# Four expert gathers under way at most, and a top-k in 18 parts between the products

**Profiler page.** How to read it: one execution, slowest core, us unless ns; L and a number is a source line. 1 busy time by engine, 2 the same in 40 slices (tenths; PEclk the granted TensorE clock), 3 DMA queues, 4 the chain that set the end, 5 groups by cost and what they waited for, 6 DMA issues and landing times.

```text
span 1331.4 us, 11906 instructions
## 1 busy us (share of the span) xinstructions
PE 1079.7 (81%) x3339; PEld 555.6 (42%) x3339; DVE 640.5 (48%) x1463; ACT 271.7 (20%) x741; POOL 548.3 (41%) x653
## 2 busy tenths in 40 slices
PE   2899998899667777767867767767779999999998
PEld 2758665784222222222322222222225545564463
DVE  3535565556656466565475575565442151202430
ACT  3012231122102011110112211020102343116130
POOL 1400001066766666766676766666662001000000
PEclk9999999999999899899999988889999988899879
DMA  9985544399999899999999999999999334034300
GB/s 347 289 303 194 185 179 154 129 333 355 355 353 386 334 349 369 387 339 351 392 358 347 388 351 351 354 372 367 370 371 360 128 127 151 0 104 139 112 0 32
DMA packets 121589, 361.66 MB, mean 272 GB/s; under 512 B 13416, under 2 KB 16240, under 8 KB 121424
## 3 DMA queue, kind: packets, MB, share of 16 engines
q0 software_dynamic: 76000, 276.39, 55.6%
q1 hardware_dynamic: 42768, 82.97, 17.4%
q10 hardware_dynamic: 2784, 1.88, 0.5%
HBM read 360.15 MB, written 1.05 MB: 271 GB/s over the span
## 4 chain that ended last, share of the span: by engine, by line
PE 40%; issue 18%; POOL 13%; DMA 9%; DVE 8%; ACT 5%; another core or an unknown queue 4%; POOLq 1%; DVEq 1%; ACTq 0%
PE bank L1140 14%; POOL wring L712 12%; PE bank L1150 8%; DMA wring<-in_peer_u,small 5%; PE bank L1331 5%; DMA wring<-in_peer_v,small 4%; PE bank L1131 3%; DVE wring L1809 3%; PE bank L1197 2%; PE bank L1211 1%; DVE R L1572 1%; PE bank L1485 1%; DMA xrow<-in_x 1%; PE bank L1484 1%
## 5 line engine op out<-in xcount | busy, mean ns | idle before, releaser
L1331 PE MATMUL bank<-wring,hT 128*128 128x512 f32 x1024 | 521.3, 641 | 190.7 <-DMA wring<-in_peer_v,small 118.5
L1331 PEld LDWEIGHTS bank<-wring,hT 128*128 128x128 f32 x1024 | 185.8, 198 | 525.8 <-issue 505.6
L1809 DVE CUSTOM_DVE_ANT_0 wring<-wring,bank 128x1024 f32<-128x1024 f32 x256 | 305.1, 1219 | 196.2 <-DMA wring<-in_peer_u,small 172.4
L712 POOL DMA_INDIRECT wring<-in_peer_v,small x256 | 243.1, 950 | 137.6 <-issue 70.9
L712 POOL DMA_INDIRECT wring<-in_peer_u,small x256 | 244.9, 957 | 98.7 <-issue 80.9
L1140 PE MATMUL bank<-wring,hT 128*128 128x512 f32 (+1 forms) x448 | 196.7, 597 | 0.0
L750 POOL TENSOR_SCALAR small<-small 128x2 f32<-128x2 f32 (+3 forms) x16 | 3.1, 194 | 385.9 <-ACTq L822 222.2
L1140 PEld LDWEIGHTS bank<-wring,hT 128*128 128x128 f32 x448 | 85.7, 194 | 103.0 <-issue 103.0
L928 ACT ACTIVATE small<-small 128x8 f32<-128x8 f32 x32 | 6.7, 209 | 545.6 <-issue 375.3
L1150 PE MATMUL bank<-hT,wring 128*128 128x256 f32 x448 | 102.2, 389 | 0.9 <-DVE hT L1589 0.9
L1150 PEld LDWEIGHTS bank<-hT,wring 128*128 128x128 f32 x448 | 86.5, 195 | 15.5 <-issue 3.6
(11 more groups left out here) (251 smaller groups left out, 907.8 us busy)
## 6 DMA issues: line engine op xcount, KB each, us to landing
wring<-in_w_in SPq DMA_DIRECT2D x14, 2048.0 KB, 8.9
wring<-in_ada_w SPq DMA_DIRECT2D x8, 2048.0 KB, 11.1
wring<-in_w_out SPq DMA_DIRECT2D x6, 2048.0 KB, 10.9
wring<-in_ada_w SPq DMA_DIRECT2D x8, 1024.0 KB, 16.4
wring<-in_peer_wq SPq DMA_DIRECT2D x4, 2048.0 KB, 12.0
wring<-in_peer_u,small POOLq DMA_INDIRECT x256
wring<-in_peer_v,small POOLq DMA_INDIRECT x256
wring<-in_w_in SPq DMA_DIRECT2D x2, 1792.0 KB, 14.4
```

What stands on the lines that cost most here:

```text
L712: pool.indirect_dma_start(dst, None, table, bass.IndirectOffsetOnAxis(index, 0)).then_inc(landed, 16)
L1331: last = pe.matmul(pb[half][:, :], diag[:, b * GROUP + s, :], vgat[:, s, half * 512:(half + 1) * 512], start=False, stop=False, skip_group ...
L1809: dve.tensor_tensor_reduce(urow[:, s, :], urow[:, s, :], h_psum(t), 1.0, 0.0, ALU.mult, ALU.add, a8[:, b, s:s + 1]).then_inc(u_free, 1)
```

**Old kernel.**

| what | value |
|---|---|
| median of 3 runs | 1322.14 us |
| the profiled execution's own time | 1333.26 us |
| its span | 1331.4 us |
| mean granted TensorE clock | 0.951 |
| queue of the gathers (q0) | 76000 packets, 276.39 MB, 55.6% of 16 engines |
| GpSimd, `u` gathers L712 | x256, 244.9 us busy, 957 ns each |
| GpSimd, `v` gathers L712 | x256, 243.1 us busy, 950 ns each |
| VectorE, products L1809 | x256, 305.1 us busy, 1219 ns each, 196.2 us idle before them |
| TensorE, products L1331 | x1024, 521.3 us busy, 641 ns each, 190.7 us idle before them |
| VectorE, MAX8 L1739 | x48, 13.0 us busy, 35.7 us idle before them, 34.7 of it remote |

**Reference program.**

```python
def peer(h, wq, subkeys, u_tab, v_tab):
    # h: 256 tokens x 1024; 8 heads; two halves of a query, 128 keys each
    ...  # scores of both halves, 16 best of each, 16 best of the 16 x 16 sums
    # ids = 128 * i1 + i2; gates = softmax of the 16 best sums
    ...
    # a = gelu(sum over d of u_tab[ids] * h) * gates
    # y = sum over the 128 chosen experts of a * v_tab[ids]
...
x = x + g2 * peer(h2, peer_wq[l], peer_subkeys[l], peer_u[l], peer_v[l])
```

**Modification.** Before a gather, GpSimd also waits for the landing of the gather of the same table two slots back, which is the fourth gather back while `u` and `v` alternate. It reads the indices from `ids` directly, without copies. Its loop over the pieces is written out. VectorE's choice of the next piece's experts is cut in 18 parts, each put after one product. The multiplication by the gates of a group is put after the first or second product of the next group. The end of the first token tile is put between products of the next piece, and ScalarE's norms of it likewise.

```diff
-            def stage_ids(dst, n):
-                wait_alone(pool)
-                chain.link(pool.tensor_copy(dst, ids[:, bass.ds(n * GROUP, GROUP)] if not isinstance(n, int)
...
-            def u_rows(n, s, b, first=False):
-                if not first:
+            IN_FLIGHT = 4
+
+            def u_rows(n, s, first=False):
+                if first:
+                    if s >= IN_FLIGHT:
+                        pool.wait_ge(u_landed[s - IN_FLIGHT], 16)
+                else:
+                    two_back(u_landed, n, s)
                     pool.wait_ge(u_free, (n - 1) * GROUP + s + 1)
-                gather(urow[:, s, :], peer_u[0], idu[:, b, s:s + 1], u_landed[s])
+                i = n * GROUP + s
+                gather(urow[:, s, :], peer_u[0], ids[:, i:i + 1], u_landed[s])
+
+            def two_back(landed, n, s):
+
+                back = n * GROUP + s - IN_FLIGHT // 2
+                if back >= 0:
+                    pool.wait_ge(landed[back % GROUP], 16 * (back // GROUP + 1))
+
+            def v_rows(n, s):
+                two_back(v_landed, n, s)
+                if n > 0:
                     pool.wait_ge(v_free, (n - 1) * GROUP + s + 1)
...
-            piece(0, 0, first=True)
-            with pool.Fori(1, PIECES - 1) as k:
-                chain.loop(k - 1, 2 * GPP)
-                piece(k * GPP, k)
-                chain.end_loop(PIECES - 2)
-            piece(NG - GPP, PIECES - 1, last=True)
+                u_rows(0, s, first=True)
+            for k in range(PIECES):
+                piece(k)
...
-            def piece(k, t, next_piece, first=False):
-
-
-                steps = {0: [best_halves], 1: [best_pairs], 2: [experts_and_gates]}
-                if first:
-                    steps = {1: [best_halves], 2: [best_pairs, experts_and_gates]}
+            def piece(k, t, next_piece, first=False, finish=None):
+
+
                 for b in range(GPP):
-                    peer_group(k * GPP + b, b % 2, t)
...
+                    n = k * GPP + b
+                    for s in range(GROUP):
+                        product(n, b % 2, s, t)
+                        if s == (0 if first and b == 1 else 1) and not (first and b == 0):
+                            weights(n - 1, (b + 1) % 2)
+                        if next_piece:
+                            i = b * GROUP + s - (GROUP if first else 0)
...
+                            if 0 <= i < 16:
+                                choose(k + 1, i)
+                            if i == (15 if first else 16):
+                                choose(k + 1, 16)
+                            elif i == 20:
+                                choose(k + 1, 17)
+                        if finish is not None and s in (5, 7):
+                            finish(b, s)
...
```

More of the change, by code:

```diff
@@ L493, in program @@
         w8 = small[:, 144:160].rearrange("p (b s) -> p b s", b=2)
-        idu = small[:, 160:176].bitcast(U32).rearrange("p (b s) -> p b s", b=2)
-        idv = small[:, 176:192].bitcast(U32).rearrange("p (b s) -> p b s", b=2)
         decay = small[:, 192:200].rearrange("p (a c) -> p a c", a=2)
@@ L712, in gather @@
                 pool.indirect_dma_start(dst, None, table, bass.IndirectOffsetOnAxis(index, 0)).then_inc(landed, 16)
-            def stage_ids(dst, n):
-                wait_alone(pool)
-                chain.link(pool.tensor_copy(dst, ids[:, bass.ds(n * GROUP, GROUP)] if not isinstance(n, int)
-                                            else ids[:, n * GROUP:(n + 1) * GROUP]))
-            def u_rows(n, s, b, first=False):
-                if not first:
-                    pool.wait_ge(u_free, (n - 1) * GROUP + s + 1)
-                gather(urow[:, s, :], peer_u[0], idu[:, b, s:s + 1], u_landed[s])
@@ L724, in v_rows @@
-            def v_rows(n, s, b, first=False):
-                if not first:
-                    pool.wait_ge(v_free, (n - 1) * GROUP + s + 1)
[L727 to L737, removed]
-                    for s in range(GROUP):
[L739 to L743, removed]
+            IN_FLIGHT = 4
@@ new lines, in v_rows, with piece @@
+            def v_rows(n, s):
+                two_back(v_landed, n, s)
+                if n > 0:
+                    pool.wait_ge(v_free, (n - 1) * GROUP + s + 1)
+                elif s % (GROUP // 2) == 0:
+                    await_full(pool, ("pq", 2 + s // (GROUP // 2), 1))
+                i = n * GROUP + s
+                gather(vgat[:, s, :], peer_v[0], ids[:, i:i + 1], v_landed[s])
+            def piece(k):
+                for n in range(k * GPP, (k + 1) * GPP):
+                    ahead = n + 1
+                    if ahead < NG and ahead % GPP == 0:
+                        pool.wait_ge(ids_ready, ahead // GPP + 1)
+                    for s in range(GROUP):
+                        if ahead < NG:
+                            u_rows(ahead, s)
+                        v_rows(n, s)
@@ L765, in _ @@
             pool.wait_ge(ids_ready, 1)
-            stage_ids(idu[:, 0, :], 0)
             for s in range(GROUP):
@@ L772, in _ @@
                     await_full(pool, ("pq", 1, 1))
-                u_rows(0, s, 0, first=True)
-            piece(0, 0, first=True)
-            with pool.Fori(1, PIECES - 1) as k:
-                chain.loop(k - 1, 2 * GPP)
-                piece(k * GPP, k)
-                chain.end_loop(PIECES - 2)
-            piece(NG - GPP, PIECES - 1, last=True)
+                u_rows(0, s, first=True)
+            for k in range(PIECES):
+                piece(k)
             inverse_rms(5, (ss[:, 1:2], rstd[:, 1:2], D))
@@ L949, in _, with piece @@
                     free(act.activation(scores[:, 4 * t + g, :, :].rearrange("p a b -> p (a b)"), pb[:, :], ACT.Copy), job)
-            def piece(k, first=False, last=False):
+            def piece(k, first=False, last=False, finish=False):
                 for b in range(GPP):
@@ L954, in piece @@
                         peer_group(k * GPP + b, b % 2, first and b < 2)
-                    if b == (2 if first else 1) and not last:
+                    if finish and b == 1:
+                        norm_after(0)
+                    if finish and b == 2:
+                        act.wait_ge(x_ready, NT + 2)
+                        rms([xrow[:, 0, :]], D, [4])
+                    if b == (1 if first else 0) and not last:
                         exponentials_of_gates(k + 1)
@@ L969, in _ @@
                 piece(k)
[L970 to L974, removed]
+            piece(PIECES // NT, finish=True)
             with act.Fori(PIECES // NT + 1, PIECES - 1) as k:
@@ L1725, in steps_done, with choose @@
                     wait_alone(dve)
-            def top16(units):
+            halves = [(one_piece[:, j, :], top_v[:, j // 2, j % 2, :], top_i[:, j // 2, j % 2, :]) for j in range(4)]
+            pairs = [(cand[:, h, :], best_v[:, h, :], best_j[:, h, :]) for h in range(2)]
+            hit_rows = [P, 4, TOPK, TOPK]
+            def choose(k, part):
                 steps_done()
[L1729 to L1772, removed]
-                here = bass.ds(k * 2 * TOPK, 2 * TOPK)
[L1774 to L1782, removed]
@@ new lines, in choose @@
+                units = halves if part < 6 else pairs
+                here = bass.ds(k * 2 * TOPK, 2 * TOPK)
+                if part == 0:
+                    chain.step(dve.tensor_copy(one_piece.rearrange("p a b -> p (a b)"),
+                                               scores[:, bass.ds(k, 1), :, :].rearrange("p o a b -> p (o a b)")))
+                elif part == 6:
+                    chain.step(dve.tensor_tensor(cand.rearrange("p h (a b) -> p h a b", a=TOPK),
+                                                 bc(top_v[:, :, 0, :].unsqueeze(3), 2, TOPK, TOPK),
+                                                 bc(top_v[:, :, 1, :].unsqueeze(2), 2, TOPK, TOPK), ALU.add))
+                elif part in (1, 7):
+                    for src, v, i in units:
+                        chain.step(dve.max(v[:, 0:8], src))
+                elif part in (2, 8):
+                    for src, v, i in units:
+                        chain.step(dve.max_index(i[:, 0:8], v[:, 0:8], src))
+                elif part in (3, 9):
+                    for src, v, i in units:
+                        chain.step(dve.match_replace(src, v[:, 0:8], src, -3.0e38))
+                elif part in (4, 10):
+                    for src, v, i in units:
+                        chain.step(dve.max(v[:, 8:16], src))
+                elif part in (5, 11):
+                    for src, v, i in units:
+                        chain.step(dve.max_index(i[:, 8:16], v[:, 8:16], src))
+                elif part == 12:
+                    chain.step(dve.tensor_scalar(best_ab[:, :, 0, :], best_j, 4, None, ALU.logical_shift_right))
+                    chain.step(dve.tensor_scalar(best_ab[:, :, 1, :], best_j, 15, None, ALU.bitwise_and))
```

(71 more changed lines are left out.)

**Forecast.** The prediction took the expert stage's one gather queue, 1.27 us a gather, as the bound. Its terms, -30 + 15 + 9 = -6 us, with another 6 us for a steadier clock, gave 1310 us, range 1265 to 1370.

**Effect.** Slower: a run takes 8.3% more time than it did.

The kernel takes 1430.6 us (median of 10 runs, 1424.3 to 1446.9) against 1321.6 us before, measured beside it: a ratio of 1.083, 95% interval 1.079 to 1.087. It is 109 us slower.

What follows compares the result with a forecast made beforehand.

Steps and rivals of the forecast that it cites:

- The step that failed: Expert stage: (4.46 + 0.30) / 4 = 1.19 us a gather with four under way, just under the queue's 1.27.
- an estimated 15 us for unevenness: Expert-stage gathers under the limit of four: 3 hundredths of a microsecond more on each, 15 us slower.
- the rival: Expert stage: four under way don't fill the queue, 1.50 us a gather, 33 us over, 1355 us; slower overall 0.34.
- the tail: Last group, only v gathers, two under way: 2.4 us each rather than 1.27, 8 gathers cost 9 us more.
- The gain of 30 us from the spread top-k: Expert stage: top-k in 18 parts and a shorter queue remove about half of GpSimd's 60.9 us of two waits.
- a fetch that stands behind the gathers: Expert stage: remote waits shrink with a shorter queue ahead of any such fetch; part of the 30 us gain.
- The steadier clock: TensorE: a steadier clock was allowed another 6 us of gain.

**Why the prediction was wrong.**

The main cause, shown: with at most four gathers under way the queue isn't kept full. Put alone into the kernel before, the limit gives 1442.0 us, 9.2% more; taken out of the kernel after, it gives 1328.4 us, within 0.6% of before; with six under way instead of four the kernel takes 1331.1 us.

**The step that failed: a lone gather's time was taken for that of one among four.** The first gather, alone in the queue, took 4.46 us from its start to its product on VectorE. With 0.30 us before an issue this was divided by four, 1.19 us a gather, and compared with the queue's 1.27 us: full, to be charged an estimated 15 us for unevenness. Both times were too small. After the change, a `u` gather took 5.71 us on average from its start to its product (of the 216 started between 300 and 1010 us, the 204 for which VectorE stood waiting). The `u` gather that was held back until such a landing started 0.80 us after that product (168 of the 216), not 0.30 us. (5.71 + 0.80) / 4 = 1.63 us a gather. The traces agree: from the first gather to the last `v` gather that alternates with a `u` (503 intervals) the mean rose from 728.5 / 503 = 1.45 us to 826.5 / 503 = 1.64 us: 98.0 us where the sum had 15. So the division by four holds, and the two terms in it were too small. By these numbers 0.31 us of the error of 0.44 us a gather is the longer landing and 0.13 us the slower restart; no run changed one of the two alone.

The trace before had a warning that was passed over, in the fourth gather and its product:

```profile
270.03 0.94 POOL L712 DMA_INDIRECT wring<-in_peer_u,small  x1 [0.30 <-issue]
...
276.69 1.22 DVE L1809 CUSTOM_DVE_ANT_0 wring<-wring,bank 128x1024 f32<-128x1024 f32 x1 [0.82 <-DMA wring<-in_peer_u,small]
```

The fourth gather started when none of the three before it had let a product start, and took 6.66 us to its own, where the first had taken 4.46; the second and third took 5.23 and 5.85. It isn't a clean case of four, as four more were issued behind it by 276.69.

The Trainium skill, "DMA: Bandwidth & Descriptors", section "Anatomy of one DMA", fits one DMA by 2.0 us fixed, "≈constant", plus bytes over 436 GB/s; an estimate by that page is 3.2 us for 0.524 MB. The lone gather comes near: 4.46 us less 1.08 us of issue is 3.38 us. The gather of 640.95 us after the change took more: 5.65 us less 0.94 is 4.71 us. Whether its fixed part grew, or its rows waited for those of the other gathers, no run here tells apart.

**Forecast as the rival, with too small a size.** The prediction named four gathers that don't fill the queue as its strongest way to slower, at 1.50 us a gather and 1355 us. The mechanism was right. The pace was 1.64 us, and the tail came on top. The 33 us of that rival were themselves too large for 1.50 us: they were counted from a stage of 735 us up to the last landing, while the first and the last gather start 740.9 us apart in the trace before (266.12 and 1007.02).

**The tail, right in kind.** In the last group only `v` gathers remain, so two are under way. 9 us were charged, and it cost 14.1 us (26.5 us against 12.4 for the last eight intervals). The gathers were 3.3 us apart there rather than the 2.4 forecast. Landing time under load can be a part of it, but the DMA engines weren't theirs alone: from 1110 to 1115 us they moved 393 GB/s, where gathers 3.3 us apart are 159, and the rest was weights for the layers behind. The two weren't told apart.

**The gain of 30 us from the spread top-k did not come.** Without the limit the change is worth nothing that can be measured (ratio 1.002, 0.998 to 1.006). The prediction expected half of 60.9 us of GpSimd's waits to go: for buffers that TensorE frees, and for something remote. With the limit of four they did fall, to 21.2 us, but 145.2 us of waits for landings stood in their place. Without the limit they were 55.6 and 31.2 us, against 43.8 and 17.1 before. VectorE's own remote waits were 42.6 us, against 42.3. With a group's gate product put back to the end of its group the time was again 1.002 of before. Remote waits did vanish, wholly, from the waits of all four engines between 300 and 1010 us wherever the limit of four stood, with the top-k spread or in blocks. So the shorter queue removed them, as the prediction thought possible, and the spreading did not; but what removed them cost 109 us. What the remote waits are was not shown. The prediction spoke of a fetch that stands behind the gathers. The profile's two instruction queues don't bear this out: before the change they carried no packet from 434 to 681 us, where six of these waits ended, one of them the 5.78 us before 664.73. The cause of these waits stays open.

The Trainium skill, "Runtime: NRT & Kernel Launch", section "Instruction fetch mechanics", says that a taken branch can force a fetch before execution goes on, and prefers written-out code. No run here tests it alone; with GpSimd's loop written out and no limit its remote waits were 31.2 us, not fewer than the 17.1 us with the loop.

**The steadier clock did not come in the stage, and the clock did not decide the time.** 6 us were allowed for it. Over the stage TensorE's mean granted clock was 0.95 before, 0.89 after, and 0.96 with the limit alone, the slowest of these kernels.

**What to carry to other kernels.**

A limit on transfers under way is sized by their landing time under load, not by that of a lone one, and wants a margin: here four cost 13% of the mean pace (1.64 against 1.45 us a gather), and six were enough. Take that time from a trace where several are under way, as issue to landing, add what the waiting engine needs to start again (0.80 us here), or count how many are out when the queue runs at its best rate. A wait that vanishes from the profile is no gain if it vanishes because its engine is now slowed by something else.

**What the runs showed of the hardware.**

With at most four gathers under way the packets themselves took longer. From 400 to 900 us, the 16 engines' busy time over packets is 0.951 x 8000 us / 49671 = 153 ns a packet before (16 engines of 500 us each are 8000 us), and 0.910 x 8000 / 43766 = 166 ns with four under way (167 ns with the limit alone; 153 and 154 ns without the limit and with six). Of the 12% fewer bytes, the lower busy share (91.0 against 95.1%) accounts for about 4 points, and longer packets for about 8. So a high busy share of the DMA engines, 0.91, didn't mean that the queue moved what it could. Why the packets took longer was not shown.

Nearly all of the loss lies between four and six under way: 319, 360, 364 and 360 GB/s in the middle of the stage with four, six, eight and no limit. Five was not run.

With four under way, GpSimd started 168 of its 216 `u` gathers between 300 and 1010 us 0.80 us after VectorE had started the product of the landing that both waited for. Gathers that waited for nothing followed 0.30 us after the end of the one before.
